# A router worked tile by tile inside the last output projection, an ordered first load queue, and expert tables made in three parts

**Profile.** The page is one execution under the profiler, slowest core; times in us unless marked ns, Lnnn a source line. Parts: engine busy times, 40 slices in busy tenths (PEclk is TensorE's granted clock), DMA queues, the critical chain, the costliest instruction groups (busy, mean ns, idle before and its releaser), DMA issues.

```text
span 1848.7 us, 27402 instructions
## 1 busy us (share of the span) xinstructions
PE 1784.2 (97%) x10460; PEld 1591.7 (86%) x10460; DVE 1416.7 (77%) x1483; ACT 1092.6 (59%) x1055; POOL 73.3 (4%) x100
## 2 busy tenths in 40 slices
PE   7999999999999999969999999999999999999995
PEld 7899999999998999957888888888888888888884
DVE  6575667777765855568889798898898987988984
ACT  4354445333445344447777777777777777777773
POOL 1241000000000400000000000000000000000000
PEclk9999999999999999979999999999999999999998
DMA  9845645554543535348999999999999999999990
GB/s 346 262 142 165 190 160 160 163 179 146 174 152 126 160 115 170 135 152 305 375 366 346 330 366 348 373 355 336 348 353 368 366 345 329 361 356 370 354 366 26
DMA packets 253025, 487.07 MB, mean 263 GB/s; under 512 B 8000, under 2 KB 97120, under 8 KB 252640
## 3 DMA queue, kind: packets, MB, share of 16 engines
q1 hardware_dynamic: 247504, 466.64, 72.2%
q0 software_dynamic: 4336, 17.46, 2.7%
q10 hardware_dynamic: 1056, 1.18, 0.2%
HBM read 477.38 MB, written 7.88 MB: 262 GB/s over the span
## 4 chain that ended last, share of the span: by engine, by line
issue 66%; PE 27%; DVE 3%; ACT 2%; POOL 1%; DMA 0%; DVEq 0%; POOLq 0%; ACTq 0%
PE psum L1770 8%; PE psum L1772 8%; PE psum L1771 8%; POOL attn L748 1%; DVE w_lo L1081 1%; ACT attn L868 1%; PE psum L1746 0%; PE psum L1745 0%; PE psum L1744 0%; ACT w_hi L782 0%; DMA vec<-in_vecs 0%; PE psum L1634 0%; DVE attn L1187 0%; ACT h_hi L792 0%; POOL attn L744 0%
## 5 line engine op out<-in xcount | busy, mean ns | idle before, releaser
L1373 DVE TENSOR_TENSOR e_lo<-ring,e_hi 128x2048 fp32r<-128x2048 f32 x224 | 512.3, 2291 | 91.9 <-ACT e_hi L970 91.2
L970 ACT ACTIVATE e_hi<-ring 128x2048 fp32r<-128x2048 f32 x224 | 429.4, 1918 | 185.9 <-PE psum L1916 93.3
L1081 DVE TENSOR_TENSOR w_lo<-ring,w_hi 128x1024 fp32r<-128x1024 f32 x218 | 267.3, 1232 | 166.9 <-ACT w_hi L782 165.3
L1770 PE MATMUL psum<-h_hi,w_hi 128*128 128x288 f32 x1248 | 373.9, 300 | 19.2 <-DVE w_lo L1081 17.3
L1771 PE MATMUL psum<-h_lo,w_hi 128*128 128x288 f32 x1248 | 370.5, 297 | 0.0
L1772 PE MATMUL psum<-h_hi,w_lo 128*128 128x288 f32 x1248 | 369.3, 296 | 0.0
L1898 PE MATMUL psum<-e_hi,he_hi 128*128 128x512 f32 x896 | 356.2, 398 | 0.2 <-ACT he_lo L976 0.2
L782 ACT ACTIVATE w_hi<-ring 128x1024 fp32r<-128x1024 f32 x218 | 230.0, 1058 | 209.9 <-PE psum L1772 192.8
L1900 PE MATMUL psum<-e_hi,he_lo 128*128 128x512 f32 x896 | 351.9, 393 | 0.0
L1899 PE MATMUL psum<-e_lo,he_hi 128*128 128x512 f32 x896 | 351.4, 392 | 0.0
L1373 DVE TENSOR_TENSOR e_lo<-spare,e_hi 128x2048 fp32r<-128x2048 f32 x112 | 256.3, 2289 | 37.5 <-ACT e_hi L970 37.4
(11 more groups left out here) (286 smaller groups left out, 2000.5 us busy)
## 6 DMA issues: line engine op xcount, KB each, us to landing
ring<-in_e_w SPq DMA_DIRECT2D x224, 1024.0 KB, 5.7
spare<-in_e_w SPq DMA_DIRECT2D x112, 1024.0 KB, 5.5
ring<-in_w_in SPq DMA_DIRECT2D x56, 1024.0 KB, 5.1
ring<-in_w SPq DMA_DIRECT2D x33, 1024.0 KB, 5.4
ring<-in_w_branch SPq DMA_DIRECT2D x12, 1024.0 KB, 5.1
ring<-in_w_out SPq DMA_DIRECT2D x8, 1024.0 KB, 5.2
bias_ext<-attn POOLq DMA_DIRECT2D x2, 2048.0 KB, 9.6
bias<-bias_ext POOLq DMA_DIRECT2D x2, 1536.0 KB, 14.2
```

Source lines behind the costliest of these rows:

```text
L970: nc.scalar.activation(e_hi[c % BUFS][:, :], expert_ring[s][:, 0:PIECE_W], ACT.Copy).then_inc(piece_rounded, 1)
L1081: nc.vector.tensor_tensor(low, src, high.bitcast(f32), ALU.subtract).then_inc(split, 1)
L1373: nc.vector.tensor_tensor(e_lo[buf][:, :], expert_ring[s][:, 0:PIECE_W], e_hi[buf][:, :].bitcast(f32), ALU.subtract).then_inc(piece_split, 1)
L1770: nc.tensor.matmul(bank(name), high, src[0][:, k, :], start=(k == 0), stop=False)
```

**Starting point.**

- median of 3 runs: 1851.99 us (1850.62 to 1852.6)
- the profiled execution: 1850.58 us, span 1848.7 us
- busy: TensorE, VectorE, ScalarE: 1784.2, 1416.7, 1092.6 us
- longest single wait of TensorE (first matmul, for a split weight): 13.5 us
- last matmul of the last output projection, first expert matmul: 784.93, 828.75 us
- bias stored for the second layer, first scores read on VectorE: 47.9, 85.5 us

**Task.**

```python
def encoder(x):
    for l in range(2):
        h = rmsnorm(x, norm_mix_g[l])
        ua, va, q, k, v, cin, gb, gc, gates = split(h @ w_in[l])
        a = gelu(ua) * gmlp(rmsnorm(gelu(va), gmlp_norm_g[l]))
        b = softmax(q @ k.T * DH ** -0.5 + relbias[l]) @ v
        c = gb * causal_conv3(gc * cin)
        m = sum(sigmoid(gates[i]) * (branch[i] @ w_branch[l, i]) for i in range(3))
        x = x + m @ w_out[l]
        h = rmsnorm(x, norm_ffn_g[l])
        x = x + (swiglu(h, w1, w3, w2) if l == 0 else moe(h))
    return rmsnorm(x, final_norm_g)

def moe(h):
    logits = h @ w_router + b_router
    top_v, top_i = top_k(logits, 2)
    w = softmax(top_v)
    return sum(w_of(e) * swiglu(h, w1[e], w3[e], w2[e]) for e in range(8))
```

**Change tried.**

- Router: each 128-feature tile of the last projection is added to the residual, multiplied by its gain, transposed and multiplied with the router's weights while the projection goes on. The norm's factor is left out of these rows and is applied to the logits, to the slot weights and, as a scale, inside the expert's SiLU. Squares are summed over tiles and turned into a sum per token by products with one column.
- Counts are four products in place of nine. Dummy products stand ahead of them and ahead of the kernel's first product.
- Slot weights are read next to the gathers; the job tables are made in three parts between the splits of the first expert pieces.
- The gains, the first weight matrix, the input in four parts and the next weights go in this order on one queue. The attention bias tables start after the third weight load; the second layer's is made after the first layer's loads.
- The first expert pieces lie in other load and split buffers.

```diff
--- before
+++ after
...
 MAX_JOBS = EXPERTS + 4
+LOGITS_BANK, COUNTS_BANK = 6, 7
+FILLERS = 16
 BIAS_W = 384
+WARM = 20
 EXT = 512
 
...
-    g += [("out", l, j) for j in range(DT)]
+    if l == 0:
+        return g + [("out", l, j) for j in range(DT)]
+    return g
+
+
+def last_groups():
+
+    g = [("out", 1, j) for j in range(BT)]
+    for k in range(DT - 1):
+        g += [("out", 1, k + 1)] * (k + 1 in range(BT, DT)) + [("ht", k)]
     return g
...
     return PIECES * u - 2 + k if u else k
+
+
+def ring_slot(c):
+
+    return (c + RING) % EXPERT_RING
+
+
+def split_buffer(c):
+
+    return (2, 0, 1, 3)[c % BUFS]
...
             def mixer(l):
                 for n in mixer_matrices(l):
                     i = STREAM[n]
+                    if i == 1:
+                        x_dram = x_t.rearrange("(k p) t -> p k t", p=P)
+                        for k in range(4):
+                            sp.dma_start(x[:, 2 * k:2 * k + 2, :], x_dram[:, 2 * k:2 * k + 2, :]).then_inc(x_in[k], 16)
                     s = slot_of(i)
                     if n[0] == "branch":
...
                         c = SEGMENT[n[0]] * 512 + n[2] * 256
                         load(i, tall(s), w_in[l, :, c:c + 256].rearrange("(k p) c -> p k c", p=P))
 
+            sp.dma_start(vec[:, :], vecs).then_inc(vec_in, 16)
             mixer(0)
...
-                s = c % EXPERT_RING
+                s = ring_slot(c)
...
-            def bias_rows():
-
-                for l in range(2):
-                    if l:
-                        pool.wait_ge(ext_stored, 16 * l)
...
+            def bias_rows(l):
+
+                pool.dma_start(ext[:, :, EXT // 2 - 1:EXT - 1],
...
-            pool.wait_ge(ext_stored, 32)
+            pool.wait_ge(slot_loaded[2], 16)
+            bias_rows(0)
+            bias_tiles(0)
             layer_inputs(0)
-            bias_tiles(0)
+            bias_rows(1)
...
-            x_dram = x_t.rearrange("(k p) t -> p k t", p=P)
-            for k in range(2):
-                act.dma_start(x[:, 4 * k:4 * k + 4, :], x_dram[:, 4 * k:4 * k + 4, :]).then_inc(x_in[k], 16)
-            act.wait_ge(zeroed, 3)
+            act.wait_ge(zeroed, 1)
+            nc.scalar.activation(first_act[:, :], eps[:, :], ACT.Copy)
...
                     for k in range(DT):
                         x_high(n, k)
-                        if k % 4 == 3:
-                            round_lead(first + k // 4)
+                    round_lead(first + 1)
+                    round_lead(first + 2)
                     for k in range(DT):
                         square(n, k)
-                    round_lead(first + 2)
                 round_lead(first + 3)
...
-                if l:
-                    for c in range(CHUNKS):
-                        round_lead(OUT_FIRST[l] + CHUNKS + c)
-                    for k in range(DT):
-                        square(3, k)
-                    root(3)
-                else:
+                if l == 0:
...
             act.wait_ge(state_stored, 64)
-            act.wait_ge(zeroed, 4)
-            for hf in range(2):
-                for n, (t0, rows) in enumerate(TILES):
-                    evacuate(("htok", n, hf), tok_hi[0:rows, n, hf * 512:(hf + 1) * 512], rows, 512, tok_high_ready)
+            act.wait_ge(rows_stored, 32)
+            act.wait_ge(values_stored, 64)
+
+            def token_square(k):
+
+                act.wait_ge(x_ready, DT + k + 1)
+                if k >= 2:
+                    act.wait_ge(tile_summed, max(1, k - 2))
+                nc.scalar.activation(token_sq[k % 2][:, :], x[:, k, :], ACT.Square).then_inc(tile_squared, 1)
+
+            def token_high(k):
+
+                act.wait_ge(bank_full, GROUP[("ht", k)][1] + 1)
+                if k == 0:
+                    act.wait_ge(zeroed, 5)
+                src = bank(("ht", k), P, 384).rearrange("p (n c) -> p n c", n=3)
+                c = slice(k * P, (k + 1) * P)
+                nc.scalar.activation(tok_hi[:, 0:2, c], src[:, 0:2, :], ACT.Copy)
+                nc.scalar.activation(tok_hi[0:DEC, 2, c], src[0:DEC, 2, :], ACT.Copy).then_inc(tok_high_ready, 1)
 
             def round_piece(p, c):
 
...
-                nc.scalar.activation(e_silu[:, :], psum[:, 0, :], ACT.Silu).then_inc(unit_silu, 1)
+                side = 0 if u % PAIR_UNITS < JOB_UNITS else 2
+                if u % JOB_UNITS == 0:
+                    act.wait_ge(slot_w_ready, p * 2 + (1, 2, 3)[job_of(u)])
+                nc.scalar.activation(e_silu[:, :], psum[:, 0, :], ACT.Silu, scale=slot_w[:, 2 * side + 1:2 * side + 2]
+                                     ).then_inc(unit_silu, 1)
 
...
+                    if (u, k) != (1, 0):
+                        round_piece(p, piece_no(u, k))
                     after_piece(p, u, k)
                     if gathers and (u == 11 and k >= 3 or u == 12 and k < 5):
...
-            for c in range(BUFS):
+            for j in range(CHUNKS):
+                round_lead(OUT_FIRST[1] + CHUNKS + j)
+                token_square(j)
+                if j:
+                    token_high(j - 1)
+            round_piece(0, 0)
+            for j in range(CHUNKS, DT):
+                if j == DT - 1:
+                    nc.scalar.activation(rs[:, 11, 0:1], eps[:, 0:1], ACT.Sqrt)
+                token_square(j)
+                token_high(j - 1)
+            act.wait_ge(bank_full, GROUP[("logits",)][1] + 1)
+            nc.scalar.activation(rs[:, 8, :], bank(("logits",), P, 27)[:, 24:27], ACT.Sqrt, bias=eps[:, 0:1]).then_inc(token_root, 1)
+            token_high(DT - 1)
+            act.wait_ge(chunk_used, LEAD_CHUNKS)
+            for c in range(1, BUFS):
                 round_piece(0, c)
             act.wait_ge(gap_ready, 1)
             nc.scalar.activation(rs[:, 5, :], rs[:, 4, :], ACT.Exp).then_inc(gap_exp, 1)
...
 
 
-            nc.vector.memset(psum[:, :, :], 0.0).then_inc(zeroed, 1)
             nc.vector.memset(eps[:, :], EPS).then_inc(zeroed, 1)
             nc.vector.memset(mean_w[:, :], 1.0 / D).then_inc(zeroed, 1)
...
             for l in range(2):
                 n, first = NORM_OF_LAYER[l], MIXER_FIRST[l]
+                if l == 0:
+                    low_lead(first)
                 for k in range(BT if l else 0, DT):
                     x_low(n, k)
-                    if l == 0 and k % 4 == 3:
-                        low_lead(first + k // 4)
+                if l == 0:
+                    low_lead(first + 1)
+                if l == 0:
+                    low_lead(first + 2)
                 sum_squares(n)
...
                 dve.wait_ge(bias_loaded, 16 * (l + 1))
+                dve.wait_ge(ext_stored, 32)
...
+                        if (l, hf, b) == (1, 1, 1):
+                            dve.wait_ge(rows_stored, 32)
+                            dve.wait_ge(values_stored, 64)
+                            nc.vector.memset(tok_lo[:, 2, :].bitcast(f32), 0.0)
+                            nc.vector.memset(tok_hi[:, 2, :].bitcast(f32), 0.0).then_inc(zeroed, 1)
...
                     merged_low(k)
-                for j in range(DT):
+                for j in range(DT if l == 0 else 0):
                     full(("out", l, j))
                     ins = nc.vector.scalar_tensor_tensor(out=x[:, j, :], in0=bank(("out", l, j)), scalar=0.5, in1=x[:, j, :],
                                                          op0=ALU.mult, op1=ALU.add)
                     ins.then_inc(x_ready, 1)
                     if j < CHUNKS:
                         low_lead(OUT_FIRST[l] + CHUNKS + j)
-                    elif l == 0 and j < DT - 1:
+                    elif j < DT - 1:
                         low_lead(DENSE_FIRST + j - CHUNKS)
-                    if l == 0:
-                        x_low(1, j)
-                if l:
-                    dve.wait_ge(x_ready, DT * (l + 1))
-                    norm(3, VEC_FFN + DT, h_ready)
-                else:
+                    x_low(1, j)
+                if l == 0:
...
-            dve.wait_ge(state_stored, 64)
-            nc.vector.memset(tok_lo[:, 2, :].bitcast(f32), 0.0)
-            nc.vector.memset(tok_hi[:, 2, :].bitcast(f32), 0.0).then_inc(zeroed, 1)
-            done(nc.vector.tensor_copy(ident_r[:, :], ident[:, :]))
-            for hf in range(2):
-                for n, (t0, rows) in enumerate(TILES):
-                    dve.wait_ge(tok_high_ready, 3 * hf + n + 1)
-                    c = slice(hf * 512, (hf + 1) * 512)
-                    nc.vector.tensor_tensor(tok_lo[0:rows, n, c], bank(("htok", n, hf), rows, 512),
...
             def low_piece(p, c):
 
-                s, buf = c % EXPERT_RING, c % BUFS
+                s, buf = ring_slot(c), split_buffer(c)
                 dve.wait_ge(piece_rounded, p * PAIR + (c + 1))
                 nc.vector.tensor_tensor(e_lo[buf][:, :], expert_ring[s][:, 0:PIECE_W], e_hi[buf][:, :].bitcast(f32),
                                         ALU.subtract).then_inc(piece_split, 1)
 
```

(224 more changed lines are left out.)

189 lines of the change are left out of this document (78 added, 111 removed).

**Estimate beforehand.** TensorE was taken to bound the expert stage and set the end. Router 15 us, first matmul 4 and dummy matmuls 2, less 1 for the bias table, sum to 20 us won: 1832 us, range 1825 to 1841.

**Outcome.** Faster: a run takes 1.3% less time than it did.

The changed kernel takes 1828.12 us (median of four runs, 1827.15 to 1830.16) against 1852.22 us for the kernel before beside it: ratio 0.9873, 95% interval 0.9858 to 0.9889. The profiled execution took 1827.44 us with a span of 1825.7 us, 23.0 us less span than before. Both profiled executions are quick ones of their kernels.

What follows compares the result with a forecast made beforehand.

Steps and rivals of the forecast that it cites:

- The transposes and logits move into the projection, at a cost of about 8 us there: Router: nearly all of the 9.2 us of transposes and logits move into the projection, still costing TensorE about 8 us.
- TensorE's wait of 13 us for VectorE goes away: Router: the 13.0 us wait for VectorE, said to round four expert pieces before it picks experts, goes away.
- The norm ahead of the transposes goes away: Router: the norm ahead of transposes and logits goes away, part of about 15 us won there; no size of its own.
- About 20 us remain after the last tile: Router, last tile to first expert matmul: sums, logits, picking, counts, placing, gathers and slot weights together take 20 us.
- One ordered queue brings the first matmul to 9 us: Start: vec, one weight matrix and x in order on one queue bring the first matmul from 13.5 to 9, winning 4 us.
- Dummy matmuls may win 2 us: Start: dummy matmuls ahead of the slow first real matmuls may win 2 us.
- The late bias table takes 1 us back: Attention: the second bias table is stored up to some 78 us, about when the scores ask for it; costs 1 us.
- the rival that it holds the scores: Attention: the late bias table holds the scores some 6 us; with load-paced experts 1858 us; chance of slower 0.04.
- What is won ahead of the expert stage reaches the end: Expert stage: TensorE, busy 999 of 1019 us, sets the end, so gains ahead of it should reach the end.
- the rival in which loads pace it: Expert stage: loads at 338 GB/s set the pace, earlier start becomes waits; with held scores 1858 us; chance of slower 0.04.

**Why the prediction was right on the time, and wrong on some of its terms.**

**Main cause.** 1832 us was forecast. The kernel takes 1828.1 us in place of 1852.2 because the router lets the experts start 18.2 us sooner after the last output projection begins (50.95 us in place of 69.15), and the start of the kernel gives 5.7 more. These 18.2 us split by runs into three parts. In the old kernel, with only VectorE's four splits of expert weights (the subtraction that gives the low part) moved behind the tables that say which token goes where, the stretch from the projection's end to the first expert matmul fell from 43.7 to 35.1 us: 8.6. With the whole change, but the transposes and logits put back behind the projection, it was 25.6: 9.5 more, for the norm, the counts and the tables. Moving the transposes and logits into the projection gave the last 0.1, which is less than the clock moves between two runs (the first 24 gathers took 3.07 us in one of these two and 5.46 in the other).

**The transposes and logits move into the projection, at a cost of about 8 us there.** They do, and it wins nothing. They cost TensorE there what they cost behind it: the projection grew from 25.46 to 31.63 us for six tiles, 1.03 us a tile, and behind it a tile took 0.98 us at the full clock in the run with the tile work put back. That run took 51.08 us from the projection's begin to the first expert matmul against 50.95. An engine that is full in both places gained nothing from the place. The prediction had priced this rightly in kind, taking 8 us for the cost inside, which was 6.2.

**TensorE's wait of 13 us for VectorE goes away.** This is the step that carried the router, and it held: the splits stood in VectorE's queue ahead of the picking of experts, though no product needed them until after it. (The prediction has VectorE rounding these pieces; ScalarE rounds, and VectorE splits.) VectorE before:

```profile
802.29 8.90 DVE L1373 TENSOR_TENSOR e_lo<-ring,e_hi 128x2048 fp32r<-128x2048 f32 x4 [0.51 <-ACT e_hi L970]
```

and after, where one split stands inside the projection and the next behind the making of the 0/1 matrix (the spread):

```profile
795.25 2.28 DVE L1438 TENSOR_TENSOR e_lo<-spare,e_hi 128x2048 fp32r<-128x2048 f32 x1
```

Moving all four in the old kernel won 8.6 us; putting three back ahead of the picking in the new one lost 9.8, since the first then also waited 3.95 for ScalarE.

**The norm ahead of the transposes goes away.** It held as well. Before, 7.2 us lay between the projection's end (785.06) and the first transpose (792.30), in 16 mean products (4.04 us) and a chain of ScalarE and VectorE over 288 columns. Since the scale of a token can be applied to its logits, the new kernel needs one number per token, and its reciprocal is a tenth as long. The two rows, before and after:

```profile
789.74 1.95 DVE L1068 RECIPROCAL rstd<-rms 128x288 f32<-128x288 f32 x1 [4.02 <-ACT rms L808]
```

```profile
789.31 0.18 DVE L1500 RECIPROCAL rs<-rs 128x3 f32<-128x3 f32 x1 [1.56 <-ACT rs L1087]
```

This part was not run alone: 7.2 is read from the traces, and the 9.5 us above hold it together with the 2.2 us that the traces show between picking and first expert matmul (17.50 to 15.35).

**About 20 us remain after the last tile.** 19.3 were measured: 4.0 until the picking (4.5 in the estimate), 3.3 for the picking (3), 1.1 for the counts of tokens per expert (2), 1.5 for the tokens' places and the spread (1.5), and 9.4 for gathers and slot weights (8.7). The last was more because of the clock. Windows of that stretch, first of the kernel before and then of the changed one (the granted clock is the third number from the end):

```profile
820.00:824.00 4.00, 3.93 (x18) 3.96 (x19) 3.45 (x28) 1.19 (x2) 0.00 (x0) 0.50 0.00 0
824.00:828.00 4.00, 4.00 (x35) 4.00 (x33) 2.79 (x20) 2.99 (x5) 0.00 (x0) 0.93 0.02 4
```

```profile
795.40:799.00 3.60, 3.51 (x16) 3.54 (x17) 3.39 (x11) 2.54 (x4) 0.00 (x0) 0.50 0.10 14
...
799.00:802.00 3.00, 3.00 (x18) 3.00 (x17) 2.64 (x6) 1.21 (x3) 0.00 (x0) 0.58 0.91 330
...
802.00:805.00 3.00, 2.78 (x25) 2.73 (x25) 0.31 (x2) 2.65 (x5) 0.00 (x0) 1.00 0.65 224
```

Before, the granted clock was 0.50 (1.2 GHz) for the first 4 us and then near 1.00 (2.4 GHz); after, it stayed at or near half for about 6.6 us. All in all the remainder came out 0.7 us under the estimate and the work inside the projection 1.8 us; with 0.7 that had been rounded off the sum, the router gave 18.2 where 15 had been taken.

**One ordered queue brings the first matmul to 9 us.** It came at 9.57, 3.9 sooner than before, but the reason given was mostly wrong, so that the 4 us of this term came out by luck. With x and the gains put back on queues of their own the first matmul was still at 10.60, and in three runs that leave the start alone it came at 9.86 to 10.18: the order of the loads is worth 0.4 to 1.0 us. The rest, about 3 us, is read from the traces and was not run alone. ScalarE before waited for the gains, then loaded its table, then rounded x, and only then the weight:

```profile
7.91 1.28 ACT L792 ACT_TABLE_LOAD   x1 [7.91 <-DMA vec<-in_vecs]
9.21 1.81 ACT L792 ACTIVATE h_hi<-x,vec 128x288 fp32r<-128x288 f32 x4
10.92 1.04 ACT L782 ACTIVATE w_hi<-ring 128x1024 fp32r<-128x1024 f32 x1
```

After, the table is loaded while nothing has landed, and the weight, with the longer way through VectorE's split, goes first:

```profile
0.78 1.28 ACT L811 ACT_TABLE_LOAD   x1 [0.78 <-PEq L2175]
...
6.58 1.06 ACT L821 ACTIVATE w_hi<-ring 128x1024 fp32r<-128x1024 f32 x1 [4.30 <-DMA ring<-in_w_in]
7.54 2.65 ACT L831 ACTIVATE h_hi<-x,vec 128x288 fp32r<-128x288 f32 x6
```

So 1.28 us of table load left the path, and the weight's rounding starts 1.33 us ahead of where ScalarE could start at all before. The Trainium skill, "ScalarE: Activation LUTs", section "What ACT_TABLE_LOAD costs", gives about 1283 ns for the load and 1380 ns for a drain; the trace agrees on the load (1.28 us), while the next activation began at 9.21, 0.02 us behind the load's end, so no drain stands on this path.

**Dummy matmuls may win 2 us.** From the first start to the last end, the first 24 real matmuls took 3.6 us in place of 5.9. But they took 4.7 in the old kernel with only the splits moved, whose start is the same, and 5.1 in the changed kernel without the dummies. There the last projection began only about 0.8 us later than the landing of the weight explains, by a single run. So about 0.8 us of the 2 is borne out.

**The late bias table takes 1 us back, and the rival that it holds the scores.** Neither came. The attention scores wait until both layers' bias tables are stored. The second was stored by 73.6 us, VectorE came to the scores at 79.3 without waiting there, and it read the first at 79.8 in place of 85.5, sooner by as much as the last projection later is.

**What is won ahead of the expert stage reaches the end.** All but 0.9 us did: that stage took 1020.83 us in place of 1019.95, with the DMA at 0.94 of its time in both. The same stage took 1020.7 to 1022.3 in four edits of the changed kernel, so 0.9 is within what it moves by itself. The three of them at 1022.2 and above had a granted clock of 0.50 to 0.55 from 1806.3 to 1809.6 us, where it was 1.00 in the fourth and in the changed kernel. TensorE's waits in the changed kernel's stage add up to 3.9 us, none of them for a load: the rival in which loads pace it was not seen.

Sum: 15 + 4 + 2 - 1 = 20 was forecast, and 18.2 + 5.7 - 0.9 = 23.0 was measured in the spans. The forecast fell short in the router and by the bias. At the start the sum of 4 and 2 was met, but not by its reasons, which gave at most 1.0 of the 4 and about 0.8 of the 2.

**What stays open.** With the 16 dummy products ahead of the counts (the fillers) taken out, the router lost the expected 0.9 us, but the expert stage 8.3 as well, with two holds of TensorE of 2.28 and 2.44 us at the loop's jumps back. It was a single run, and what holds TensorE there was not tried. One thing fits, but is not shown to be the cause: a 16 KB packet of instructions was fetched at the begin of each hold (from 1104.0 and from 1359.1 us), so that TensorE may have waited for its own instructions. The changed kernel fetches one at the same place of its loop (1101.2) without a hold. The fillers don't always win: in two runs that kept them they ran at half clock, took 4.3 and 5.4 us in place of 3.0, and the counts started 0.7 and 1.7 us after the mask was ready, where it was 0.05 in the changed kernel. The job tables in three parts and the other buffers of the first expert pieces were not run alone.

**What to carry to other kernels.**

Ask of every long operation that stands ahead of a serial chain in an engine's queue whether anything needs it before that chain ends: here moving two lines gave nearly half of the router's win. Moving work into a stage whose engine is already full gained nothing here; what gained was making the serial chain short, as with a norm kept as one number per token, and, as far as the traces tell, loading ScalarE's table before the first data lands. Price a moved piece in its new place too, and undo it alone before crediting it.

**What the runs showed of the hardware.**

TensorE's clock fell to half around the router before and after the change, but not in the same place: on the gathers in the changed kernel (795.4 to 799 at 0.50), and from 786.0 to 793.4 with the transposes and logits behind the projection, though TensorE was busy for all 7.40 us there. The 24 gathers of the high part then took 3.07 us in place of 5.46, and yet the whole was 51.1 us against 51.0. A part timed in one run can seem to lose 2 us that another wins.

Code that an edit doesn't touch also moved: in three edits that leave the start alone the last projection began 1.8 to 2.1 us later than in the profiled execution of the changed kernel, which is one of the quicker two of its four runs (1827.15 to 1830.16). In the old kernel with only the splits moved that projection ended 1.8 us later too. The traces show most of the reason. In two of the three edits TensorE ran at half clock from 103.4 to 106.8 us, where the changed kernel had the full one; of the 1.8 and 2.1 us about 1.5 each lie there, and the rest in a first matmul that came 0.3 and 0.6 later. Windows of the changed kernel, and of the one with the transposes and logits put back behind the projection:

```profile
103.40:106.80 3.40, 3.40 (x28) 3.40 (x27) 3.37 (x5) 2.25 (x4) 0.02 (x1) 1.00 0.44 136
```

```profile
103.40:106.80 3.40, 3.40 (x16) 3.40 (x16) 3.36 (x4) 2.13 (x3) 0.00 (x0) 0.50 0.37 108
```

The third edit, without the fillers, has such a stretch at 596 us, and the old kernel with only the splits moved one at 108.6 us. Why the clock falls there in one run and not in another is not shown. So of the 5.7 us read at the start up to 2 may be the run, and differences of that size were read between two marks of one stretch, not from the ends.
